# Down matmuls of a block issued in two sets, behind chunks 0 and 1 of the next block, in a fused encoder layer

### Which function is being tuned?

```python
# x: (8, 4096, 1024) float32, d_ff = 2816
h = h + 0.5 * swiglu(rms_norm(h, ffn1_norm), w_gate1, w_up1, w_down1)
u = rms_norm(h, mix_norm) @ w_in                # q 512 | k 128 | v 128 | pool channels 512
a = window_attention(rope(q), rope(k), v, sink) # 8 heads of 64, 2 kv heads, +-128 tokens
p = multiscale_pool(pc, pool_w, pool_scale)     # centred means of 2, 4, 8, 16 tokens minus the token
h = h + concat([a, p]) @ w_out
h = h + 0.5 * swiglu(rms_norm(h, ffn2_norm), w_gate2, w_up2, w_down2)
out = rms_norm(h, final_norm)
# swiglu(x, g, u, d) = (silu(x @ g) * (x @ u)) @ d
```

### What was edited?

The eight or ten down groups of a block are issued in two sets: the first two tiles behind chunk 0 of the next block, the other tiles behind its chunk 1. HID has eight buffers in place of seven, since a block of six chunks and two chunks of the next one are now held. The three parts of the next WD load are placed 1.05 units apart behind the last down group in place of 2.1. The NX buffer goes: GpSimd writes its product straight to MIXT and adds to it there, so the wait for the out projection of two tiles before comes at part 3 of the mean steps in place of part 5.

```diff
--- before.py
+++ after.py
@@ -18,7 +18,7 @@
 NCH = 22
 BLOCKS = [list(range(0, 6)), list(range(6, 12)), list(range(12, 17)), list(range(17, 22))]
 HS = 9
-HIDS = 7
+HIDS = 8
 MASKED = 1e30
 
 
@@ -144,12 +144,11 @@
     out = []
     for b, chunks in enumerate(BLOCKS):
         for ci, c in enumerate(chunks):
-            for gi in range(len(pass_groups(s))):
-                out.append(("gate", s, c, gi))
-                out.append(("up", s, c, gi))
-            if ci == 0 and (b > 0 or s > 0):
+            out += [(kind, s, c, gi) for gi in range(len(pass_groups(s))) for kind in ("gate", "up")]
+            if ci < 2 and (s, b) != (0, 0):
                 ps, pb = (s, b - 1) if b > 0 else (s - 1, 3)
-                out += [("down", ps, pb, t, nh) for t in pass_tiles(ps) for nh in range(2)]
+                tiles = pass_tiles(ps)
+                out += [("down", ps, pb, t, nh) for t in (tiles[2:] if ci else tiles[:2]) for nh in range(2)]
     if s == NPASS - 1:
         out += [("down", s, 3, t, nh) for t in pass_tiles(s) for nh in range(2)]
     return out
@@ -249,7 +248,7 @@
                     if u[2] == BLOCKS[kept_b][3] and wd_keep(s, kept_b):
                         places.append((x + 0.3, ("keep_wd", s * 4 + kept_b)))
             if u[0] == "down" and u[3] == pass_tiles(u[1])[-1] and u[4] == 1:
-                places += [(x + 0.1 + 2.1 * part, ("load_wd", u[1] * 4 + u[2] + 1, part)) for part in range(3)]
+                places += [(x + 0.1 + 1.05 * part, ("load_wd", u[1] * 4 + u[2] + 1, part)) for part in range(3)]
             if u[0] == "down" and u[2] == 3 and u[4] == 1 and PASSES[u[1]][0] == 1:
                 t = u[3]
                 places += [(x + 0.5, ("sq", t, 3)), (x + 1.0, ("rstd", t, 3)), (x + 3.1, ("final", t)),
@@ -413,7 +412,6 @@
         S8 = SUMS[:, 0, :]
         SW = sb("SW", [128, 4, 130], F32)
         NW = sb("NW", [128, 4], F32)
-        NX = sb("NX", [128, 4, 128], BF16)
         V = sb("V", [128, 4, 128], BF16)
         QT = sb("QT", [128, 2, 4, 128], BF16)
         KT = sb("KT", [128, 6, 128], BF16)
@@ -1007,7 +1005,9 @@
                         stepped += 1
                     elif part == 3:
                         e.wait_ge(mean_step, stepped)
-                        e.tensor_tensor(out=NX[:], in0=UP[:, :, u:u + 128], in1=bc(NW[:], 2, 128), op=ALU.mult)
+                        if t > 1:
+                            e.wait_ge(*full("out", t - 2, 1))
+                        e.tensor_tensor(out=MIXT[:, t % 2, 4:8, :], in0=UP[:, :, u:u + 128], in1=bc(NW[:], 2, 128), op=ALU.mult)
                         e.tensor_tensor(out=SW[:, 3, 0:129], in0=S8[:, 0:129], in1=S8[:, 8:137],
                                         op=ALU.add).then_inc(mean_step, 1)
                         stepped += 1
@@ -1026,9 +1026,7 @@
                         stepped += 1
                     else:
                         e.wait_ge(mean_step, stepped)
-                        if t > 1:
-                            e.wait_ge(*full("out", t - 2, 1))
-                        e.tensor_tensor(out=MIXT[:, t % 2, 4:8, :], in0=SE, in1=NX[:], op=ALU.add).then_inc(pooled, 1)
+                        e.tensor_tensor(out=MIXT[:, t % 2, 4:8, :], in0=SE, in1=MIXT[:, t % 2, 4:8, :], op=ALU.add).then_inc(pooled, 1)
                 elif kind == "through_in":
                     j = s[1]
                     if j >= 2:
```

### What did one profiled run look like?

One profiled execution on the slowest core, in us unless ns is written; L12 is line 12 of the kernel. 1 busy time (PEld: TensorE's weight loads), 2 busy tenths in 40 slices (PEclk: granted clock), 3 DMA queues, 4 the chain that ended last, 5 costly groups with the idle time before them and its releaser, 6 DMA issues.

```text
span 2324.8 us, 40344 instructions; the slowest of 8 cores (2299.4 to 2324.8 us)
## 1 busy us (share of the span) xinstructions
PE 2252.8 (97%) x12755; PEld 1129.8 (49%) x12980; DVE 1362.2 (59%) x2356; ACT 793.8 (34%) x1532; POOL 463.4 (20%) x821
## 2 busy tenths in 40 slices
PE   5999999999999999999999999999999999999998
PEld 3565544445444455445454445444454455554443
DVE  3456664466644666556754576645765467667644
ACT  2123541234422344124541144312443125534311
POOL 2122331222311222002210032101321012213100
PEclk9999999999999999999999999999999999999999
DMA  8999878889777944545335453354524454333343
GB/s 168 191 178 233 175 172 163 147 225 241 174 212 169 288 138 137 183 158 185 102 125 179 148 172 111 118 172 146 193 95 144 152 179 156 119 109 120 121 170 126
DMA packets 131852, 377.30 MB, mean 162 GB/s; under 512 B 12336, under 2 KB 12848, under 8 KB 131648
## 3 DMA queue, kind: packets, MB, share of 16 engines
q1 hardware_dynamic: 93056, 261.13, 33.9%
q0 software_dynamic: 38160, 113.56, 24.8%
q10 hardware_dynamic: 432, 0.02, 0.0%
HBM read 395.89 MB, written 51.38 MB: 192 GB/s over the span
## 4 chain that ended last, share of the span: by engine, by line
PE 91%; DMA 4%; issue 2%; ACT 1%; DVE 1%; POOL 0%; DVEq 0%; ACTq 0%; POOLq 0%; SPq 0%
PE ps L603 49%; PE ps L617 25%; PE ps L716 5%; PE ps L641 4%; PE ps L646 2%; DMA WGU<-wgu 2%; PE ps L628 2%; PE ps L681 2%; PE ps L669 1%; DMA WGU<-wgu1b 1%; PE ps L693 1%; DMA WD<-wd 0%; PE ps L658 0%; DMA XS<-x 0%; ACT XN L751 0%
## 5 line engine op out<-in xcount | busy, mean ns | idle before, releaser
L603 PE MATMUL ps<-XNT,WGU 128*128 128x512 bf16 (+2 forms) x5848 | 1260.5, 369 | 27.9 <-DMA WGU<-wgu 11.4
L603 PEld LDWEIGHTS ps<-XNT,WGU 128*128 128x128 bf16 x5984 | 577.0, 98 | 636.3 <-issue 63.2
L617 PE MATMUL ps<-WD,HID 128*128 128x512 bf16 x2743 | 634.4, 381 | 7.6 <-DMA WD<-wd 2.8
L736 ACT ACTIVATE TH<-ps 128x512 f32<-128x512 f32 (+1 forms) x374 | 213.2, 570 | 1009.5 <-PE ps L603 1009.4
L822 DVE SCALAR_TENSOR_TENSOR SG<-TH,ps 128x512 bf16<-128x512 f32 (+1 forms) x374 | 244.2, 653 | 413.5 <-ACT TH L736 412.7
L839 DVE SCALAR_TENSOR_TENSOR H<-ps,H 128x512 f32<-128x512 f32 x512 | 348.3, 688 | 203.2 <-PE ps L617 198.3
L617 PEld LDWEIGHTS ps<-WD,HID 128*128 128x128 bf16 x2816 | 270.8, 98 | 328.8 <-issue 26.9
L827 DVE TENSOR_TENSOR HID<-ps,SG 128x512 bf16<-128x512 f32 (+1 forms) x374 | 246.8, 660 | 149.6 <-PE ps L603 124.1
L1044 POOL TENSOR_SCALAR SS<-SS 128x1 f32<-128x1 f32 x128 | 37.5, 293 | 1059.3 <-ACT JUNK L743 1056.6
L793 ACT ACTIVATE P<-SC,NM 128x385 bf16<-128x385 f32 (+1 forms) x256 | 153.6, 603 | 91.5 <-DVE NM L895 90.6
L890 DVE SCALAR_TENSOR_TENSOR SC<-ps,MASK 128x384 f32<-128x384 f32 (+1 forms) x256 | 127.9, 541 | 47.9 <-PE ps L669 47.6
(11 more groups left out here) (76 smaller groups left out, 1233.8 us busy)
## 6 DMA issues: line engine op xcount, KB each, us to landing
WGU<-wgu2b SPq DMA_DIRECT2D x144, 512.0 KB, 3.6
WGU<-wgu1b SPq DMA_DIRECT2D x136, 512.0 KB, 4.2
WGU<-wgu POOLq DMA_DIRECT2D x72, 512.0 KB, 9.1
WD<-wd2b SPq DMA_DIRECT2D x69, 512.0 KB, 4.5
WD<-wd1b SPq DMA_DIRECT2D x61, 512.0 KB, 5.6
WD<-wd POOLq DMA_DIRECT2D x30, 512.0 KB, 9.6
out<-H POOLq DMA_DIRECT2D x28, 512.0 KB, 6.2
H<-x POOLq DMA_DIRECT2D x27, 512.0 KB, 7.5
```

Of the source, the lines that this page charges most:

```text
L603: i = e.matmul(out=PS[bank(*s)][:, 0:nn], lhsT=w[:, 0 if kind == "gate" else 1, k, :], rhs=XNT[ps % 2][:, k, o:o + nn], start=(k == 0), st ...
L617: i = e.matmul(out=PS[bank(*s)][:], lhsT=HID[:, hid_slot(ps, c), li * 128:(li + 1) * 128], rhs=WD[:, ci, nh * 512:(nh + 1) * 512], start=( ...
L736: e.activation(out=TH[:, k % 2, 0:nn], in_=PS[bank(*s)][:, 0:nn], func=AF.Tanh, scale=0.5).then_inc(tanh_done, 1)
```

### How fast was the old version?

| | |
|---|---|
| median of 3 runs | 2324.51 us (2323.16 to 2471.64) |
| the profiled execution | 2326.43 us, span 2324.8 us on its slowest core |
| spans of the 8 cores | 2299.4 to 2324.8 us |
| busy share of the span | TensorE 97%, VectorE 59%, ScalarE 34%, GpSimd 20% |
| chain that ended last | TensorE 91%, DMA 4%, issue 2%, ScalarE 1%, VectorE 1% |
| HBM | 395.89 MB read, 51.38 MB written |

### What was predicted before the run?

The prediction took TensorE to set the end, with about 1 us of waits in the middle stretches. Its sum was 2324.5 + 5 (late WD casts) - 1 (later passes), about 2328 us, range 2317 to 2343.

### Did it help?

Change in run time: +0.6%.

The changed kernel took 2338.76 us against 2323.84 us, a ratio of 1.006 with a 95% interval of 1.0046 to 1.0074: slower by 0.6%, some 14 us, within the predicted range (2317 to 2343) but well above its middle.

A forecast was written before the change was run, and what follows sets the result against it.

The forecast's parts named there:

- Nothing to gain in the middle, as TensorE has about 1 us of waits in a stretch: Two middle stretches: TensorE busy 143.87 and 144.00 of 145 us, so reordering the same matmuls gives back next to nothing.
- later passes: minus 1 us: Later passes: the new order of matmuls was summed as a gain of 1 us.
- Shorter gap for WD, hidden in the second half: WD reload gap shrinks from 17 to 21 us to 14 to 17 us; bf16 loads, 4.5 to 5.6 us, stay hidden.
- Two to four cast blocks late by 1 to 3 us, plus 5 us: First four stretches, DMA 0.83 to 0.96 busy: of some 13 cast blocks, two to four late, costing 5 us.
- The WD term: The plus 5 us expected from late casting loads of WD in the first four stretches.
- The close parts keep the loads hidden: Tighter places put WD's three parts out within 4 us, so its load stays hidden in the second half.
- The buffers and the MIXT write are free: Pooling term in MIXT and the earlier wait are on GpSimd, busy 20% of the span and off the chain.
- The strong way to slower, 2376 us, every cast block 4 us late: All 13 cast blocks come 4 us late, 52 us, giving 2376 us; slower by over 2% had chance 0.03.

### Why the forecast had the right side and too small a size

The kernel took 2338.8 us against 2323.8 (ratio 1.006, 1.0046 to 1.0074). The forecast was 2328 us, a loss of 4: the side was right, the time fell inside the range of 2317 to 2343 because the range was wide, and of the steps behind it one had the wrong sign and one was too small. Times of passes below are from one profiled execution of each kernel, mean of its eight cores, a pass running from its first gate weight load to that of the next; passes 0 to 5 are those with weights still to cast. Four kernels span the two edits that matter; passes 0 to 5, with TensorE's waits there for WGU and WD loads:

| | WD parts 2.1 units apart | WD parts 1.05 units apart |
|---|---|---|
| down groups in one row | 903.9 us (WGU 15.5, WD 1.4) | 912.0 us (WGU 23.1, WD 0.1) |
| down groups in two sets | 938.6 us (WGU 8.0, WD 30.5) | 913.6 us (WGU 16.7, WD 5.8) |

(The upper left one has the new buffers; the kernel before took 905.2 us, and its waits were 14.3 and 2.0. The upper right one has the old buffers.)

**The main cause is the later release of WD, in passes whose loads have no slack.** The second set frees WD a chunk (3 to 4 us) later. With the loads spaced as before, two sets in place of one row cost 35 us in passes 0 to 5 (938.6 against 903.9), and WD waits grow from 1.4 to 30.5 us. WGU waits fall by 7.5 us, while TensorE also gets less clock: granted 0.980 on average over passes 0 to 5 against 0.991 with the row, worth some 10 us by an estimate from these shares. The closer parts take 25 us of it back (913.6), but by putting WD loads ahead of WGU loads: in the old single row, where WD had time enough, they cost 8 us (912.0; timed, 0.35%, interval 0.21 to 0.49%). What is left of the pair is 8.4 us against the kernel before. Passes 6 to 15 show no such loss in any of the kernels: they load bf16 copies, DMA is about 0.45 busy, and in the changed kernel WD lands 3.9 us or more ahead of its first use on the mean of the cores (with two sets and wide parts the least is 0.4 us, and TensorE waits 0.1 us for it in all). The DMA engines were 0.94 to 0.98 busy in the first 290 us.

The 8.4 us are not all WD. On the mean of the cores TensorE's waits there grew by 3.8 us for WD, 2.4 us for WGU and 2.7 us for hosted attention steps (the copy PT and the probabilities P). The growth at the hosted steps is there in every kernel with two sets and in none with one row, as in the later passes. So by these waits about half of the 12 us lost on the mean of the cores belongs to the loads and half to the hosted steps. On the slowest core, which sets the time, the loads weigh more: waits for WGU and WD grew from 19.7 to 33.1 us, those for PT, P and MIXT from 4.1 to 9.8 us.

The late release alone was not isolated from the new order of the matmuls. With one row and the loads placed later in the list, WD in fact came late in pass 0 only (its last parts landed 5 to 7 us later); passes 0 and 1 took 12 us more, which fits.

The Trainium skill's page "DMA: Bandwidth & Descriptors", section "Issuing engines are not separate DMA queues", says that transfers share the same 16 engines whichever engine started them. The traces fit this without isolating it: with two sets and wide parts TensorE also waited for a load on SyncE's queue, once for 7.4 us, beside 30.8 us for those on GpSimd's.

**The second cause is in the hosted steps: 3.9 us in passes 7, 9, 11, 13 and 14, and the 2.7 us of waits named above.** In passes 7, 9 and 11, which grew by 0.6 to 0.8 us each, the attention and out projection of the last tile now stand among down groups of 1.2 us, where they had stood among gate and up groups of 1.7 to 1.9 us. TensorE waits some 1 us for ScalarE's copy of PT. When these attention matmuls were moved back by one down group, the wait moved to the copy of MIXT and the passes stayed at 165.2 us against 164.5 before. That the split's order is the cause there is shown by the pass times: 164.5 to 164.6 us in the four kernels with one row that have pass times, 165.1 to 165.3 in all three with two sets. For passes 13 and 14 the same is seen only in the traces' pass times and waits (XN, PT), and no mend of the places was tried that recovers the time.

Point by point:

- *Nothing to gain in the middle, as TensorE has about 1 us of waits in a stretch.* The reading was right. The step from it, "later passes: minus 1 us", failed: passes 6 to 15 lost 3.4 us in all. A stretch without idle time cannot gain from a new order but can lose, and the argument looked at VectorE's evictions only, not at ScalarE's copies between hosted steps.
- *Shorter gap for WD, hidden in the second half.* Right: the need came 3.9 us earlier in pass 8, and 7.6 us of slack remained of 8.0.
- *Two to four cast blocks late by 1 to 3 us, plus 5 us.* The WD term was about right by itself: WD waits grew by 3.8 us on the mean of the cores (2.0 to 5.8). The term was too small, as it left out what the same loads do to WGU (waits of 14.3 us grew to 16.7) and the hosted steps' 2.7 us; the early passes lost 8.4 us.
- *The close parts keep the loads hidden.* The forecast counted them as a help only. They are one, worth 25 us with the two sets, but they cost 8 us in the row before; a load put ahead in the list was paid for by the load behind it (WGU waits 14.3 to 23.1 us).
- *The buffers and the MIXT write are free.* Right: with them alone the ratio was 1.0001 (0.999 to 1.0012).
- *The strong way to slower, 2376 us, every cast block 4 us late.* The mechanism exists: two sets with wide parts took 2361.6 to 2373.2 us in three runs of four. The close parts prevented it.

Why pass 1 lost most, 6.9 us, is known in part. In the changed kernel the last block loaded in pass 0 lands 0.3 us before its first down matmul in pass 1, and the next one 0.7 us before its own (2.7 and 6.8 us in the kernel before); with the close parts alone these margins are 8.8 and 11 us, and pass 1 loses nothing. TensorE's waits in pass 1 grew by 2.2 us for WD, 1.8 us for ScalarE's normed rows XN, 1.1 us for WGU and 1.1 us for P. What stays open is the chain behind the XN and WGU parts, and how the loss with the close parts alone comes to lie in passes 0, 3, 4 and 5.

### What carries over to other kernels?

When a change moves the last reader of a single-buffered tile, price the reload window in the busiest phase of DMA, not in the mean: here one chunk less was free where the DMA engines were 0.45 busy and, with the loads spaced as before, cost 35 us in the passes where they were 0.74 to 0.98 busy. If the reload is then issued earlier, name the load that it overtakes and price that too. And when hosted work is placed by position among matmuls, compare how long the matmuls between two dependent steps last before and after; here 0.5 us less under a copy showed up as a wait, which moved along the chain when one step alone was shifted. A load's place in the list is not a time: before a delay is read as tested, look in the trace for when the load was issued.

### What did the runs show that was not expected?

Two edits that are each a loss, 35 us and 8 us in the early passes, came to only 10 us together (913.6 against 903.9 us), so neither one's effect could be read from the sum. The sum of the WGU and WD waits in those passes was 16.3 us before, 22.5 after, 23.2 with the close parts alone and 38.5 with two sets and wide parts: the order of the loads changes which load is waited for as much as how long.
